# Four staged tiles, an earlier second rotary product and separate banks for turned queries at the opening of a latent-attention stage

## The chip, the core and the metric

The kernel runs on one core of a Trainium2 chip. The core has a matrix engine (TensorE, PE in the rows), a vector engine (VectorE, DVE), a scalar engine (ScalarE, ACT), a general engine (GpSimd, POOL), and a queue engine that issues transfers (SyncE, SP). Matrix results go to PSUM, which here is used as eight banks of 128 partitions by 512 words. The engines run their own instruction streams and wait for each other by semaphores. The metric is the device time of one execution in microseconds; the median of three runs counts.

## What is computed

A hybrid encoder layer over 512 + 1024 tokens, which the kernel holds as 12 tiles of 128 tokens: one input projection feeds retention heads and latent-attention heads, both are mixed by one output projection, and a mixture of experts follows. The part that matters here is latent attention, for 4 heads:

```python
qh = einsum(rmsnorm(cq, g_q), w_q_up)            # 256 -> 4 heads x (128 plain + 64 rotary)
qn, qr = qh[..., :128], rope(qh[..., 128:])
kvh = einsum(rmsnorm(ckv, g_kv), w_kv_up)        # 128 -> 4 heads x (128 keys + 128 values)
kn, vm = kvh[..., :128], kvh[..., 128:]
krr = rope(kr)                                   # one 64-wide rotary key for all heads
s = (qn . kn + qr . krr) * scale
mla_out = softmax(s) . vm
mix = concat(ret_out, mla_out); x = x + mix . w_out; x = x + moe(rmsnorm(x))
```

## The kernel before

The program has a projection stage (with the retention heads), the latent stage, a mix stage (output projection and routing) and an expert stage. Projection and latent stage stand in one block: each engine goes from one to the other without a barrier, as its own semaphores let it. The order of work on each engine is written out by hand. A barrier closes the block; the mix and expert stages follow, with their own transfers of expert weights.

All products are made in three passes: an operand is rounded to the matrix engine's format (the "upper" part, by ScalarE) and the remainder (the "rest" or "lower" part, by VectorE or GpSimd) is kept beside it.

**Tiles.** The projection stage writes each tile's normed latent (256 columns of cq, 128 of ckv, 64 of the rotary key) to scratch memory. The latent stage reads the tiles back: `load_tile(t)` on SyncE puts tile t into a stage buffer, `upper_tile(t)` on ScalarE makes the two rounded copies (lines 1045 and 1046), `lower_tile(t)` on GpSimd makes the three rests (lines 1053, 1055, 1057) and counts `s_clo`. There are three stage buffers, `t % 3`, so the load of tile 3 waits for the rests of tile 0. ScalarE does tiles 0 and 1 in the projection stage's list, then the square (line 650) and root (line 654, with a table load) of the last retention tile, then the rounding of the folded query weights (`take_m`, line 1455), then tiles 2 and 3. GpSimd does tiles 0 to 3, then the last product of the retention (line 357), tile 4, the write of the retention's last turned tile (line 361), tiles 5 to 11.

**TensorE's list at the opening**: folded query weights (24 products of 128x128), `rotary(0)` (the rotary query product of tiles 0 and 1), `values(0)` and `values(1)` (turn the rounded values and their rests of tiles 0 to 3, line 1252), `queries(0)`, `rotary(1)` (tiles 2 and 3), `queries(1)`, `turn_last` (the retention's last tile, line 381), `queries(2)`, `queries(3)`, `turn(0)` and `turn(1)` (turn the rotated queries, line 1309), `scores(0)`, `scores(1)`, and then a loop over 48 units (a unit is 128 queries of one head): scores of the unit after next, work set aside, transposes of the softmax weights (line 1354), and every fourth unit the product with the values.

**ScalarE and VectorE**: ScalarE rounds the queries (`take_queries`, line 1467), the rotated queries (`rot_hi`, line 1472) and copies the turned ones out (`take_turned`, line 1478, four halves for turns 0 and 1). VectorE makes the rests of values and queries (1627, 1632), rotates (`rotate`, lines 1647 to 1652, the sum in 1652) and makes the rests of the rotated queries (`rot_lo`, 1657). Then come the row maximum (1679, VectorE), the exponential (1512, ScalarE, with a table load before the first) and the normalisation (1690).

**Banks.** `ps[0]` and `ps[1]` are two pairs of banks for scores; before that the four queries use their four halves. `pt` is a pair of banks for turned things, `pz` and `po` are single banks. `side[0]` and `side[1]` are the second halves of `ps[0]` and `ps[1]`. Before the change `rotary(1)` writes `pz`, and both `turn(0)` and `turn(1)` write the two banks of `pt`.

Of the kernel before, what the change touches and what calls it, by code (L numbers as in the profile page):

```python
# [142 lines left out]
def phase_project(nc, block, sems, space, lat, x_all, x_turned_all, w_in, g_mix, g_q, g_kv, rope, ident_d, log_decay, gn_g, dist_d, index_d, span_d,  # L143
                  mid, mixT, w_cat):
    shared, absorb, ident = space.shared, space.absorb, space.ident
    with ExitStack() as ctx:
# [112 lines left out]
        def _(sp):  # L259
# [50 lines left out]
            for t in range(N):  # L310
# [9 lines left out]
                else:  # L320
                    sp.wait_ge(s_pq, N)
                    lat.load_weights(sp)
                    for i in range(3):
                        lat.load_tile(sp, i)
# [219 lines left out]
        def _(act):  # L544
# [177 lines left out]
            lat.upper_tile(act, 1)  # L722
# [261 lines left out]
class Latent:  # L984


    def __init__(self, nc, space, mid, w_cat, sem):
# [7 lines left out]
        self.stage = [words(f"c_late{i}", Space.KEYS + 4 * TOK + 512 * i, 512) for i in range(3)]  # L995
        self.s_absorb, self.s_w, self.s_whi, self.s_wlo = sem("absorb"), sem("w"), sem("whi"), sem("wlo")
        self.s_ct = [sem(f"ct{i}") for i in range(3)]
# [6 lines left out]

    def load_tile(self, sp, t):

        sp.wait_ge(self.s_cst, 16 * (t + 1))
        if t >= 3:
            sp.wait_ge(self.s_clo, t - 2)
        sp.dma_start(self.stage[t % 3], self.mid[t][:, M_CT:M_CT + 512]).then_inc(self.s_ct[t % 3], 16)  # L1010
# [29 lines left out]
    def upper_tile(self, act, t):  # L1040

        act.wait_ge(self.s_ct[t % 3], 16 * (t // 3 + 1))
        cols = slice(t * P, (t + 1) * P)
        x3 = self.stage[t % 3].rearrange("p (k i) -> p k i", k=4)
# [3 lines left out]
    def lower_tile(self, pool, t):  # L1048
# [3 lines left out]
        x3 = self.stage[t % 3].rearrange("p (k i) -> p k i", k=4)  # L1052
# [20 lines left out]
def phase_latent(nc, block, sems, space, lat, ahead, x_all, w_out, mixT, turn_last, take_last, bank_of_turned, bank_of_outputs):  # L1073

    with ExitStack() as ctx:
# [79 lines left out]
        def r_bank(n):  # L1155
            return (po[:], pz[:], side[0], side[1], side[0], side[1])[n]

        def turned(n, half):

            if n < 2:  # L1160
                return pt[:, half * 512:(half + 1) * 512]
            return pz[:] if half == 0 else side[n % 2]

        @block.sync
        def _(sp):
# [16 lines left out]
            for t in range(3, TILES):  # L1182
                lat.load_tile(sp, t)
# [42 lines left out]
        def _(pe):  # L1226
# [28 lines left out]
            def queries(g):  # L1255
# [3 lines left out]
                if g == 1:  # L1259
                    pe.wait_ge(s_vlo, 1)  # L1260
                elif g == 3:
# [12 lines left out]
            def rotary(n):  # L1274
# [3 lines left out]
                if n == 1:  # L1278
                    pe.wait_ge(s_vhi, 1)
                elif 2 <= n < 4:  # L1280
                    pe.wait_ge(s_qlo, 2 * n - 2)
                else:
                    if n:
                        pe.wait_ge(s_aev, 2 * n - 2)
# [9 lines left out]
            def turn(n):  # L1294
# [4 lines left out]
                elif n == 1:  # L1299
                    pe.wait_ge(s_aev, 2)  # L1300
                elif n == 2:
                    pe.wait_ge(s_turn, 2)
# [23 lines left out]
            def scores(u):  # L1326
# [5 lines left out]
                pe.wait_ge(s_qlo, g + 2 if u == 17 else g + 1)  # L1332
                pe.wait_ge(s_aev, 4 if s == 0 else 12)
# [81 lines left out]
            rotary(0)  # L1415
            bank_of_turned(pe)
# [3 lines left out]
            rotary(1)  # L1420
# [31 lines left out]
        def _(act):  # L1452
# [131 lines left out]
            split_tile(2)  # L1584
            split_tile(3)
            take_values(0)
            take_queries(0)
            rot_hi(0)
            take_queries(1)
            take_last(act)  # L1590
            take_queries(2)
            take_queries(3)
# [1238 lines left out]
```

## Time and profile before

| what | value |
|---|---|
| median of three runs | 1507.46 us (1506.25 to 1508.58) |
| the profiled execution | 1506.92 us |
| its span, first to last instruction | 1505.1 us |
| mean granted TensorE clock, as a share of 2.4 GHz | 0.974 |
| TensorE busy | 1395.8 us, 93% |
| VectorE, ScalarE, GpSimd busy | 72%, 57%, 27% |
| the opening of the latent stage | about 435 to 468 us |

Busy shares are averages over stages with different limits; a single stretch is read from the engines' instructions in order of time. There, a row gives the start, the duration, the engine, the line, what is written and read, and in brackets how long the engine stood idle before it and what ended that. On a busy engine the next instruction can start about 0.1 us before the one before it has ended. In the rows `pa` is PSUM, `shared`, `absorb` and `c_work` are working memory, `c_late` a stage buffer.

### The profile page before, as it was taken

How to read it: one execution, taken by the hardware profiler on the slowest of the kernel's cores; microseconds unless marked ns; L12 is line 12 of the kernel's file. 1: busy time of each engine (PE TensorE's matmuls, PEld its weight loads, DVE VectorE, ACT ScalarE, POOL GpSimd, SP SyncE). 2: the span in 40 equal slices, each digit the busy share in tenths (PEclk: the TensorE clock that was granted, in tenths of full speed). 3: DMA queues.
4: the chain of work that ended last, by engine and by line, in shares of the span. 5: the costliest groups of instructions: out<-in, count | busy, mean ns of one | idle time of the engine just before them, and what ended most of it. 6: DMA issues, size and time to landing. Idle time of an engine off the chain costs nothing.

```text
span 1505.1 us, 23102 instructions
## 1 busy us (share of the span) xinstructions
PE 1395.8 (93%) x8472; PEld 1153.2 (77%) x8472; DVE 1085.1 (72%) x1526; ACT 858.4 (57%) x1028; POOL 401.0 (27%) x282
## 2 busy tenths in 40 slices
PE   5999899999988999999999769999999999999993
PEld 3788788888877788787888558888888777777771
DVE  4766776344456777774666778999988888888875
ACT  5644344334446555453444447777777777777764
POOL 2000111111133000000122233666533333444431
PEclk9999999999999999999999879999999999999996
DMA  8344421222221110014667549999999999999987
GB/s 277 110 155 143 149 97 52 104 84 78 71 84 50 56 57 29 29 42 141 211 226 254 205 158 355 385 384 393 393 395 382 381 367 371 372 377 379 381 281 290
DMA packets 63242, 329.12 MB, mean 219 GB/s; under 512 B 11862, under 2 KB 18406, under 8 KB 50882
## 3 DMA queue, kind: packets, MB, share of 16 engines
q1 hardware_dynamic: 45906, 278.60, 48.8%
q0 software_dynamic: 17264, 49.56, 10.8%
q8 instruction: 45, 0.74, 0.2%
q14 instruction: 27, 0.22, 0.0%
HBM read 285.06 MB, written 51.80 MB: 224 GB/s over the span
## 4 chain that ended last, share of the span: by engine, by line
PE 28%; DMA 15%; issue 4%; DVE 3%; ACT 3%; SPq 0%; POOLq 0%; DVEq 0%; POOL 0%; ACTq 0%
PE acc L96 8%; DMA plain<-in_w_gate 8%; PE acc L98 8%; PE acc L97 8%; DMA odd_gate<-in_w_gate 3%; ACT shared L1864 2%; DMA plain<-in_w_down 1%; PE acc L2520 1%; PE acc L2068 1%; PE acc L2490 1%; DMA plain<-s_x_mid 1%; DMA s_x_mid<-plain 1%; DMA s_h_rows<-plain 1%; PE acc L2079 1%; DVE plain L2655 1%
## 5 line engine op out<-in xcount | busy, mean ns | idle before, releaser
L96 PE MATMUL acc<-shared,split 128*128 128x512 f32 x936 | 375.2, 401 | 6.1 <-DVE split L1869 3.5
L98 PE MATMUL acc<-shared,split 128*128 128x512 f32 x936 | 367.2, 392 | 0.0
L1869 DVE TENSOR_TENSOR even_lo<-plain,shared 128x4096 fp32r<-128x4096 f32 x48 | 211.7, 4421 | 6.8 <-ACT shared L1864 5.7
L96 PEld LDWEIGHTS acc<-shared,split 128*128 128x128 f32 x936 | 177.4, 189 | 42.7 <-DVE split L1869 3.7
L96 PE MATMUL pa<-shared,a_xT_hi 128*128 128x512 f32 (+1 forms) x480 | 192.5, 401 | 17.2 <-DVE a_w_lo L736 14.1
L98 PEld LDWEIGHTS acc<-shared,split 128*128 128x128 f32 x936 | 176.6, 189 | 38.0
L1864 ACT CAST shared<-plain 128x4096 fp32r<-128x4096 f32 x48 | 174.3, 3633 | 39.0 <-DMA plain<-in_w_up 15.1
L98 PE MATMUL pa<-shared,a_xT_lo 128*128 128x512 f32 (+1 forms) x480 | 185.9, 387 | 0.0
L97 PE MATMUL acc<-even_lo,split 128*128 128x512 f32 x384 | 150.6, 392 | 0.0
L1869 DVE TENSOR_TENSOR split<-odd_rest,shared 128x4096 fp32r<-128x4096 f32 x31 | 137.0, 4421 | 6.3 <-ACT shared L1864 6.1
L2385 POOL DMA_INDIRECT plain<-s_h_rows,plain x32 | 134.2, 4195 | 21.4 <-issue 12.0
L1864 ACT CAST shared<-odd_rest 128x4096 fp32r<-128x4096 f32 x31 | 112.6, 3633 | 27.2 <-DMA odd_rest<-in_w_up 15.3
L2394 POOL DMA_INDIRECT s_x_mid<-plain x30 | 48.3, 1612 | 272.5 <-DVE plain L2648 270.9
L96 PEld LDWEIGHTS pa<-shared,a_xT_hi 128*128 128x128 f32 x480 | 90.8, 189 | 36.9 <-issue 11.7
L97 PE MATMUL acc<-shared,split 128*128 128x512 f32 x304 | 119.1, 392 | 0.0
L97 PE MATMUL pa<-a_w_lo,a_xT_hi 128*128 128x512 f32 (+1 forms) x288 | 111.1, 386 | 0.0
L98 PEld LDWEIGHTS pa<-shared,a_xT_lo 128*128 128x128 f32 x480 | 90.8, 189 | 17.3
L97 PE MATMUL acc<-split 128*128 128x512 f32 x248 | 96.7, 390 | 0.0
L97 PEld LDWEIGHTS acc<-even_lo,split 128*128 128x128 f32 x384 | 72.9, 190 | 14.3
L1522 ACT CAST c_pT_hi<-pa 128x512 fp32r<-128x512 f32 x80 | 44.8, 589 | 64.7 <-PE pa L1354 61.6
L2418 POOL COPY plain<-plain 128x1 f32<-128x1 f32 x28 | 79.0, 2821 | 0.0
L97 PE MATMUL pa<-shared,a_xT_hi 128*128 128x512 f32 x192 | 74.9, 390 | 0.0
(352 smaller groups left out, 2757.2 us busy)
## 6 DMA issues: line engine op xcount, KB each, us to landing
plain<-in_w_gate SPq DMA_DIRECT2D x16, 2048.0 KB
plain<-in_w_up SPq DMA_DIRECT2D x16, 2048.0 KB
plain<-in_w_down SPq DMA_DIRECT2D x16, 2048.0 KB
odd_rest<-in_w_down SPq DMA_DIRECT2D x16, 2048.0 KB
odd_gate<-in_w_gate SPq DMA_DIRECT2D x16, 2048.0 KB, 20.4
odd_rest<-in_w_up SPq DMA_DIRECT2D x16, 2048.0 KB, 21.3
a_x_turned<-in_x_turned SPq DMA_DIRECT2D x24, 512.0 KB, 3.5
a_x_row<-in_x SPq DMA_DIRECT2D x12, 512.0 KB, 4.8
```

Source lines behind the costliest of these rows:

```text
L96: pe.matmul(out, st_hi, mv_hi, start=first, stop=False)
L97: pe.matmul(out, st_hi, mv_lo, start=False, stop=False)
L98: return pe.matmul(out, st_lo, mv_hi, start=False, stop=last)
L1522: nc.scalar.copy(pT3_hi[:, at:at + 4, j * P:(j + 1) * P], pt[:, c * 512:(c + 1) * 512].rearrange("p (k i) -> p k i", k=4)).then_inc(s_phi, 1)
L1864: eng.copy(self.w_hi[m], self.raw[half][m][:, 0:4096]).then_inc(self.s_whi[m], 1)
L1869: eng.tensor_tensor(self.w_lo[half][m], self.raw[half][m][:, 0:4096], self.w_hi[m].bitcast(F32), ALU.subtract).then_inc(self.s_wlo[m], 1)
L2068: ins = pe.transpose(pt[:, k * P:(k + 1) * P], x2[:, half, k:D:KD], ident[:])
L2079: ins = pe.matmul(pr[some, 0:NG + NE], hT[:, k * P + some.start:k * P + some.stop], w_r[:, k, :], start=k == 0, stop=k == KD - 1, tile_pos ...
L2385: pool.indirect_dma_start(out=xg[half][:], out_offset=None, in_=h_rows, in_offset=bass.IndirectOffsetOnAxis(ap=index, axis=0), bounds_chec ...
L2394: pool.indirect_dma_start(out=x_rows, out_offset=bass.IndirectOffsetOnAxis(ap=index, axis=0), in_=y_sb[half][:], in_offset=None, bounds_ch ...
L2418: nc.gpsimd.tensor_copy(gate[half], lists[:, n, 1:2].bitcast(F32)).then_inc(s_copied, 1)
L2490: ins = pe.transpose(px[:, k * P:(k + 1) * P], xg[half][:, k:D:KD], ident[:])
```

## The change

Three things in the opening of the latent stage.

First, four stage buffers in place of three: tiles 0 to 3 are loaded ahead, and ScalarE rounds tiles 1 to 3 before the retention's last square. Tiles 4 and on use three of the buffers in turn; tiles 4 to 7 move up or down in ScalarE's list.

Second, `rotary(1)` stands directly behind `rotary(0)` and writes the first bank of `ps[1]`; VectorE rotates it before the first query rests.

Third, `turn(1)` writes `pz` and `side[0]`, and waits for the value's and second query's readers in place of the copies of `turn(0)`. The scores wait only for the copies that they read.

```diff
@@ SyncE and ScalarE at the end of the projection stage
-                    for i in range(3):
+                    for i in range(4):
                         lat.load_tile(sp, i)
...
             lat.upper_rest(act)
-            lat.upper_tile(act, 1)
+            for t in range(1, 4):
+                lat.upper_tile(act, t)
             square_out(N - 1)
             root_out(N - 1)
@@ stage buffers
+    def staged(self, t):
+
+        return (t, 1) if t < 4 else ((t - 4) % 3, 2 + (t - 4) // 3)
+
     def load_tile(self, sp, t):
 
+        i = self.staged(t)[0]
         sp.wait_ge(self.s_cst, 16 * (t + 1))
-        if t >= 3:
-            sp.wait_ge(self.s_clo, t - 2)
-        sp.dma_start(self.stage[t % 3], self.mid[t][:, M_CT:M_CT + 512]).then_inc(self.s_ct[t % 3], 16)
+        if t >= 4:
+            sp.wait_ge(self.s_clo, t - 3 if t < 7 else t - 2)
+        sp.dma_start(self.stage[i], self.mid[t][:, M_CT:M_CT + 512]).then_inc(self.s_ct[i], 16)
@@ banks
         def r_bank(n):
-            return (po[:], pz[:], side[0], side[1], side[0], side[1])[n]
+            return (po[:], ps[1][:, 0:512], side[0], side[1], side[0], side[1])[n]
 
         def turned(n, half):
 
-            if n < 2:
+            if n == 0:
                 return pt[:, half * 512:(half + 1) * 512]
-            return pz[:] if half == 0 else side[n % 2]
+            return pz[:] if half == 0 else side[n % 2 if n > 1 else 0]
@@ TensorE's waits: queries, rotary, turn, scores
+                elif g == 2:
+                    pe.wait_ge(s_rot, 2)
...
-                if n == 1:
-                    pe.wait_ge(s_vhi, 1)
-                elif 2 <= n < 4:
+                if 2 <= n < 4:
                     pe.wait_ge(s_qlo, 2 * n - 2)
-                else:
-                    if n:
-                        pe.wait_ge(s_aev, 2 * n - 2)
+                if n == 2:
+                    pe.wait_ge(s_aev, 4)
+                elif n >= 4:
+                    pe.wait_ge(s_aev, 2 * n - 2)
...
                 elif n == 1:
-                    pe.wait_ge(s_aev, 2)
+                    pe.wait_ge(s_vhi, 1)
+                    pe.wait_ge(s_qlo, 2)
                 elif n == 2:
-                    pe.wait_ge(s_turn, 2)
+                    pe.wait_ge(s_aev, 3)
...
-                pe.wait_ge(s_qlo, g + 2 if u == 17 else g + 1)
-                pe.wait_ge(s_aev, 4 if s == 0 else 12)
+                pe.wait_ge(s_qlo, g + 2 if u == 17 else 3 if u == 1 else g + 1)
+                pe.wait_ge(s_aev, 2 * (j // 2) + h // 2 + 1 if s == 0 else 12)
@@ TensorE's list
             rotary(0)
+            rotary(1)
             bank_of_turned(pe)
             values(0)
             values(1)
             queries(0)
-            rotary(1)
             queries(1)
@@ ScalarE's list
             take_m(1)
-            split_tile(2)
-            split_tile(3)
+            split_tile(4)
             take_values(0)
+            rot_hi(0)
             take_queries(0)
-            rot_hi(0)
+            split_tile(5)
             take_queries(1)
             take_last(act)
+            rot_hi(1)
             take_queries(2)
+            split_tile(6)
             take_queries(3)
-            rot_hi(1)
-            split_tile(4)
-            split_tile(5)
             take_turned(0)
             take_turned(1)
-            split_tile(6)
             split_tile(7)
@@ VectorE's list
             take_values(0)
+            rotate(1)
             take_queries(0)
             rot_lo(0)
             take_queries(1)
-            rotate(1)
+            rot_lo(1)
             take_queries(2)
             take_queries(3)
-            rot_lo(1)
```

The instruction lists show the moves at three places. On ScalarE, from the end of the projection stage into the latent stage; first before (behind the rounding of tile 0), then after (behind that of tile 1; line numbers are about ten higher there):

```order
L1045 CAST shared<-c_late_56 128x2x128 [waits c_ct1]
L1046 CAST c_key_hi<-c_late_56 128x2x128
L650 ACTIVATE a_late_91<-pa 128x512 [waits a_rt,a_o]
L654 ACT_TABLE_LOAD
L654 ACTIVATE a_small<-a_small 128x8 [waits a_var]
L1451 UNCONDITIONAL_BRANCH
L1455 ACTIVATE shared<-pa 128x512 [waits c_m] x2
L1045 CAST shared<-c_late_57 128x2x128 [waits c_ct2]
L1046 CAST c_key_hi<-c_late_57 128x2x128
L1045 CAST shared<-c_late_55 128x2x128 [waits c_ct0]
L1046 CAST c_key_hi<-c_late_55 128x2x128
L1460 CAST c_v_hi<-pa 128x512 [waits c_v]
```

```order
L1052 CAST shared<-c_late_57 128x2x128 [waits c_ct2]
L1053 CAST c_key_hi<-c_late_57 128x2x128
L1052 CAST shared<-c_late_58 128x2x128 [waits c_ct3]
L1053 CAST c_key_hi<-c_late_58 128x2x128
L650 ACTIVATE a_late_92<-pa 128x512 [waits a_rt,a_o]
L654 ACT_TABLE_LOAD
L654 ACTIVATE a_small<-a_small 128x8 [waits a_var]
L1460 UNCONDITIONAL_BRANCH
L1464 ACTIVATE shared<-pa 128x512 [waits c_m] x2
L1052 CAST shared<-c_late_55 128x2x128 [waits c_ct0]
L1053 CAST c_key_hi<-c_late_55 128x2x128
L1469 CAST c_v_hi<-pa 128x512 [waits c_v]
```

Tiles 2 and 3 (stage buffers 57 and, after, 58) moved from behind the folded weights to before the square, and tile 4 (buffer 55) took their place.

On VectorE, from the sum of the first rotation to the rests of the rotated queries, before and after:

```order
L1652 TENSOR_TENSOR c_rot<-absorb 128x8x64 [waits c_turn]
L1627 CAST c_v_lo<-pa 128x512 [waits c_v]
L1632 TENSOR_TENSOR c_q_lo<-pa,c_q_hi 128x512 [waits c_qhi]
L1657 TENSOR_TENSOR c_rot<-c_rot 128x8x64 [waits c_rhi]
L1632 TENSOR_TENSOR c_q_lo<-pa,c_q_hi 128x512 [waits c_qhi]
L1647 TENSOR_TENSOR absorb<-pa,rope 128x512 [waits c_rot,c_r]
L1648 TENSOR_TENSOR absorb<-pa,rope 128x8x32
L1649 TENSOR_TENSOR absorb<-pa,rope 128x8x32
L1652 TENSOR_TENSOR c_rot<-absorb 128x8x64 [waits c_turn]
L1632 TENSOR_TENSOR c_q_lo<-pa,c_q_hi 128x512 [waits c_qhi] x2
L1657 TENSOR_TENSOR c_rot<-c_rot 128x8x64 [waits c_rhi]
```

```order
L1659 TENSOR_TENSOR c_rot<-absorb 128x8x64 [waits c_turn]
L1634 CAST c_v_lo<-pa 128x512 [waits c_v]
L1654 TENSOR_TENSOR absorb<-pa,rope 128x512 [waits c_rot,c_r]
L1655 TENSOR_TENSOR absorb<-pa,rope 128x8x32
L1656 TENSOR_TENSOR absorb<-pa,rope 128x8x32
L1659 TENSOR_TENSOR c_rot<-absorb 128x8x64 [waits c_turn]
L1639 TENSOR_TENSOR c_q_lo<-pa,c_q_hi 128x512 [waits c_qhi]
L1664 TENSOR_TENSOR c_rot<-c_rot 128x8x64 [waits c_rhi]
L1639 TENSOR_TENSOR c_q_lo<-pa,c_q_hi 128x512 [waits c_qhi]
L1664 TENSOR_TENSOR c_rot<-c_rot 128x8x64 [waits c_rhi]
L1639 TENSOR_TENSOR c_q_lo<-pa,c_q_hi 128x512 [waits c_qhi] x2
```

The second rotation moved from behind two query rests to directly behind the value rests.

On TensorE, the two turns of rotated queries and the first scores, before and after:

```order
L98 MATMUL pa<-shared 128x512
L1309 MATMUL pa<-ident,c_rot 128x128 [waits c_mlo,c_rlo]
L1309 MATMUL pa<-ident,c_rot 128x128 x7
L1309 MATMUL pa<-ident,c_rot 128x128 [waits c_aev,c_rlo]
L1309 MATMUL pa<-ident,c_rot 128x128 x7
L96 MATMUL pa<-c_key_hi,c_q_hi 128x512 [waits c_clo,c_zero,c_aev,c_qlo]
```

```order
L98 MATMUL pa<-shared 128x512
L1318 MATMUL pa<-ident,c_rot 128x128 [waits c_mlo,c_rlo]
L1318 MATMUL pa<-ident,c_rot 128x128 x7
L1318 MATMUL pa<-ident,c_rot 128x128 [waits c_qlo,c_vhi,c_rlo]
L1318 MATMUL pa<-ident,c_rot 128x128 x7
L96 MATMUL pa<-c_key_hi,c_q_hi 128x512 [waits c_clo,c_zero,c_aev,c_qlo]
```

The second turn waits for the readers of the value and query banks (`c_vhi`, `c_qlo`) where it waited for the copies of the first turn (`c_aev`).

## Rows read from the trace of the kernel before

**Rows 1.** Stretches: length, each engine's busy time (instructions), granted clock, DMA share, GB/s.

```profile
442.00:446.00 4.00, 0.56 (x5) 0.36 (x3) 3.21 (x6) 0.94 (x4) 3.60 (x7) 1.00 0.39 110
...
458.00:465.00 7.00, 6.20 (x19) 4.83 (x20) 0.69 (x1) 4.45 (x9) 5.12 (x10) 0.52 0.55 149
...
560.00:600.00 40.00, 40.00 (x209) 33.40 (x208) 28.93 (x44) 21.34 (x39) 0.00 (x0) 1.00 0.09 27
```

**Rows 2.** Chain of work that ended last, expert stage: start, duration, what.

```profile
1133.23 20.38 DMA plain<-in_w_gate
```

**Rows 3.** TensorE in order of time, the opening of the latent stage.

```profile
446.11 0.63 PE L1252 MATMUL pa<-ident,c_key_hi 128*128 128x128 f32 x4 [3.54 <-POOL c_key_lo L1057]
...
448.40 0.28 PE L96 MATMUL pa<-shared 128*128 128x256 f32 x1
...
449.83 0.40 PE L96 MATMUL pa<-shared 128*128 128x512 f32 x1
...
451.58 0.48 PE L96 MATMUL pa<-shared 128*128 128x512 f32 x1
...
454.44 1.03 PE L1309 MATMUL pa<-ident,c_rot 128*128 128x128 f32 x8
458.08 1.94 PE L1309 MATMUL pa<-ident,c_rot 128*128 128x128 f32 x8 [2.61 <-ACT c_qr L1478]
460.74 0.77 PE L96 MATMUL pa<-c_key_hi,c_q_hi 128*128 128x512 f32 x1 [0.72 <-issue]
...
464.99 0.40 PE L96 MATMUL pa<-c_key_hi,c_q_hi 128*128 128x512 f32 x1
...
467.59 0.60 PE L1354 MATMUL pa<-ident,c_work 128*128 128x128 f32 x4
```

**Rows 4.** ScalarE in order of time, same stretch.

```profile
437.82 0.39 ACT L1045 CAST shared<-c_late 128x256 fp32r<-128x256 f32 x1
...
438.42 0.60 ACT L650 ACTIVATE a_late<-pa 128x512 f32<-128x512 f32 x1
439.04 1.28 ACT L654 ACT_TABLE_LOAD   x1
440.33 0.30 ACT L654 ACTIVATE a_small<-a_small 128x8 f32<-128x8 f32 x1
...
456.86 0.58 ACT L1478 CAST shared<-pa 128x512 fp32r<-128x512 f32 x1
457.34 0.59 ACT L1478 CAST c_qr<-pa 128x512 fp32r<-128x512 f32 x1
...
461.88 1.28 ACT L1512 ACT_TABLE_LOAD   x1
464.05 0.69 ACT L1512 ACTIVATE c_work<-pa,c_nmax 128x512 f32<-128x512 f32 x1 [0.89 <-DVE c_nmax L1679]
```

**Rows 5.** GpSimd in order of time, rests of tiles 1 to 3.

```profile
440.22 0.45 POOL L1057 TENSOR_TENSOR c_key_lo<-c_late,c_key_hi 64x128 fp32r<-64x128 f32 x1
442.40 0.73 POOL L1053 TENSOR_TENSOR shared<-c_late,shared 128x256 fp32r<-128x256 f32 x1 [1.73 <-ACT c_key_hi L1046]
...
443.91 0.72 POOL L1053 TENSOR_TENSOR shared<-c_late,shared 128x256 fp32r<-128x256 f32 x1
...
445.51 0.45 POOL L1057 TENSOR_TENSOR c_key_lo<-c_late,c_key_hi 64x128 fp32r<-64x128 f32 x1
```

**Rows 6.** VectorE in order of time: sums of two rotations, row maximum.

```profile
444.09 1.15 DVE L1652 TENSOR_TENSOR c_rot<-absorb 128x512 f32<-128x512 f32 x1
...
452.65 0.68 DVE L1647 TENSOR_TENSOR absorb<-pa,rope 128x512 f32<-128x512 f32 x1
...
454.03 0.69 DVE L1652 TENSOR_TENSOR c_rot<-absorb 128x512 f32<-128x512 f32 x1
...
465.19 0.69 DVE L1679 TENSOR_REDUCE c_nmax<-pa 128x1 f32<-128x512 f32 x1 [1.18 <-PE pa L1343]
```

**Rows 7.** Loads of the tiles (line 1010), from issue to landing.

```profile
DMA to landing us min/median/max: 2.6/2.9/4.2
```

More of the change, by code:

```diff
@@ L994, in __init__ @@
                                     for i in range(2))
-        self.stage = [words(f"c_late{i}", Space.KEYS + 4 * TOK + 512 * i, 512) for i in range(3)]
+        self.stage = [words(f"c_late{i}", Space.KEYS + 4 * TOK + 512 * i, 512) for i in range(4)]
         self.s_absorb, self.s_w, self.s_whi, self.s_wlo = sem("absorb"), sem("w"), sem("whi"), sem("wlo")
-        self.s_ct = [sem(f"ct{i}") for i in range(3)]
+        self.s_ct = [sem(f"ct{i}") for i in range(4)]
         self.s_chi, self.s_clo, self.s_zero = sem("chi"), sem("clo"), sem("zero")
@@ L1040, in upper_tile @@
     def upper_tile(self, act, t):
-        act.wait_ge(self.s_ct[t % 3], 16 * (t // 3 + 1))
+        i, times = self.staged(t)
+        act.wait_ge(self.s_ct[i], 16 * times)
         cols = slice(t * P, (t + 1) * P)
-        x3 = self.stage[t % 3].rearrange("p (k i) -> p k i", k=4)
+        x3 = self.stage[i].rearrange("p (k i) -> p k i", k=4)
         self.nc.scalar.copy(self.cq_hi[:, :, cols], x3[:, 0:2, :])
@@ L1051, in lower_tile @@
         cols = slice(t * P, (t + 1) * P)
-        x3 = self.stage[t % 3].rearrange("p (k i) -> p k i", k=4)
+        x3 = self.stage[self.staged(t)[0]].rearrange("p (k i) -> p k i", k=4)
         self.nc.gpsimd.tensor_tensor(self.cq_lo[:, :, cols], x3[:, 0:2, :], self.cq_hi[:, :, cols].bitcast(F32),
@@ L1180, in keep_out @@
                              oT[g % 2].rearrange("p (t i) -> p t i", t=4)).then_inc(s_ost[g % 2], 16)
-            for t in range(3, TILES):
+            for t in range(4, TILES):
                 lat.load_tile(sp, t)
```

## The prediction

> **What bounds the kernel now.** The change touches one place: the opening of the latent-attention stage. I read the span in stretches first, then each engine's instructions in order of time around 435 to 470 us. Later in the same stage TensorE is busy for all 40.00 us of a 40 us stretch [rows 1], and the end of the program is held by expert weights arriving: one transfer in the chain that ended last takes 20.38 us [rows 2]. Neither runs beside the opening. All transfers of those stages are issued behind instructions that follow the opening, so time won in the opening should reach the end.
>
> In the opening TensorE is the engine that waits. It stands still 3.54 us before the first value transposes at 446.11, until GpSimd has the rests of tile 3; 2.61 us before the second pair of query transposes at 458.08, until ScalarE has emptied the banks of the first pair; and 0.72 us before the first scores at 460.74 [rows 3]. From 458.08 on its instructions are also slow: the eight transposes take 1.94 us where the eight at 454.44 took 1.03. The stretch 458 to 465 has a mean granted clock of 0.52, which is the 1.2 GHz level for nearly all of it; 442 to 446 has 1.00, the 2.4 GHz level [rows 1]. The first weights' transposes start at 467.59; from there on the order of work and its waits are those of before.
>
> **What the change does, step by step.** Times "after" are on the clock of the trace of before; up to 437.82 nothing differs.
>
> *Four tiles staged.* ScalarE now rounds tiles 1, 2 and 3 back to back from 437.82. A tile takes 0.60 (437.82 to 438.42 [rows 4]), so tile 3 is done at 439.7 and not past the retention square, the table load and the root. GpSimd's rests of tile 1 end at 440.22 + 0.45 = 440.67. The rests of tile 2 took 442.40 to 443.91 = 1.51, those of tile 3 443.91 to 445.51 + 0.45 = 445.96, so 2.05 [rows 5]; those 2.05 ran beside VectorE's rotary sum at 444.09, itself 1.15 where the same sum alone takes 0.69 at 454.03 [rows 6]. After, rests 2 and 3 follow at once, and that sum comes only at about 445.3, so I take 1.51 twice, less the 0.04 by which one instruction starts before the other ends: done at 443.70, which is **2.26 sooner** than 445.96. Both slowed, as rests 3 were, gives 443.7 + 2 x 0.54 and only 1.18 sooner: that is the other end. TensorE starts 0.15 after GpSimd, as at 446.11: 443.85. The cost is that the square, table load and root of the last retention tile come 1.20 later (two tiles), and with them the rounding of the folded query weights, done on VectorE by about 444.0. TensorE needs these weights for the first query product at 446.1: covered by 2 us. If the cover were gone the cost would be 1.2. Two more ScalarE tile pairs, 4 and 5, move in ahead of later takes. Their loads are issued when the rests of tiles 1 and 2 are done, at 437.9 and 440.7, and land in 2.6 to 4.2 us [rows 7], so by 442.1 and 444.9; ScalarE reaches tile 4 at 442.8 (the root at 440.33, two roundings of 512 columns, and the 1.20) and tile 5 behind the first query product, at 448.2. Tiles 6 and 7 have over 3 us of such slack. SyncE only issues one load earlier, in a queue that has nothing to issue then.
>
> *Second rotary product early.* It takes 449.83 - 448.40 = 1.43 [rows 3] in either place and waits for the same tile 3. From 446.11 to 454.44 TensorE worked through with no wait, 8.33 us, this product included. The same instructions from 443.85 reach the first query transposes at 452.18. What must hold: the second bank is read before the third query product writes over it. VectorE finishes the first rotation at 446.0 (2.07 from 452.65 to 454.03 + 0.69 [rows 6]), 446.5 if its sum is slowed again; the value rests, 0.6 like its other passes over 128x512, take it to 447.06; the second rotation ends at 449.13. TensorE comes to the third query product 454.44 - 451.58 = 2.86 before the transposes [rows 3], at 449.32. So there is 0.2 to spare less the 0.15 of a signal, and if the second sum is slowed by 0.46 too, the price is 0.4. Moving this rotation ahead makes the query rests later on VectorE; their readers are the transposes at 452.18 (the first rests of the rotation done by about 450.4, the second by 451.6), so that is covered.
>
> *Turned queries in own banks.* The second pair of transposes goes into banks that the rotations and second query took, free by 451.6. The wait of 2.61 goes away; at the full clock it takes 1.03, so scores could start at 452.18 + 2 x 1.03 = 454.24 where they started at 460.74. What is late next is ScalarE. It takes the fourth query from 452.38 on (0.20 behind the start of the transposes, an estimate for the end of the last product and the signal), then four halves of turned queries, five copies at 0.48 (456.86 to 457.34), one tile at 0.60, then the table load of 1.28 [rows 4]: 452.38 + 2.40 + 0.60 + 1.28 = 456.66. The row maximum is ready before that: a scores group takes 467.59 - 464.99 - 1.43 = 1.17, so 454.24 + 1.17 + 0.69 for a reduction of the same 128x512 input, as in the row at 465.19, gives 456.1 [rows 6]. The first exponential, 0.69 long, then ends at 457.36, and the third scores follow 0.25 behind (464.99 against 464.05 + 0.69): 457.61. The first weights' transposes come 467.59 - 464.99 = 2.60 later, at **460.21** where they stood at 467.59.
>
> The sum is 7.38 us: 2.26 from the tiles; 454.24 against 460.74 makes it 6.50 (the wait of 2.61, the wait of 0.72 and the slow clock); the rest from there to 467.59. The profiled execution took 1506.92 (span 1505.1), 0.54 under the median of 1507.46; 1506.92 - 7.4 = 1499.5, and on the median **1500.1 us**. The parts with one answer (waits that are already met, one more semaphore, the different stage buffer of each later tile) cost nothing.
>
> One rule speaks against the exponential's time. Rows show the table load at 439.04 taking 1.28 and the next instruction starting at 440.33, 0.01 behind it [rows 4]. The Trainium skill, "ScalarE: Activation LUTs", section "What ACT_TABLE_LOAD costs", states about 1.38 us of drain beside the 1283 ns load. This trace does not agree for the load at 439.04; by the page the exponential would be 1.4 later and the sum 6.0.
>
> **The rivals.**
> - *The exponential is later than reckoned.* Here ScalarE is the last to arrive, after a table load that before had 0.9 us of waiting behind it (461.88 + 1.28 against 464.05), so this trace doesn't show what directly follows that load. If the exponential starts 1.4 later, between that load's row and the 464.05, the gain is 6.0: 1501.5. Against it: the load at 439.04.
> - *Rests slowed and the second rotation late.* 1.1 lost of the 2.26, and 0.4 at the third query: gain 5.9, 1501.6. Against it: rests 2 of before ran at 1.51 beside VectorE's work on PSUM, which is also what stands beside them after.
> - *The clock still falls.* A spell like that of before lasts from 458.08 to about 464.99, 6.9 us at half speed, and costs 3.45 us where TensorE works through. Gain 3.9, 1503.5. For it: it fell after the idle of 2.61. Against it: it stayed at 1.00 through 442 to 446 [rows 1] with an idle of 3.54, and the gaps that stay are 1.3 us (446.11 - 3.54 = 442.57 to 443.85) and 1.2 us (456.4 to 457.6).
> - *Slower: the clock falls at one of these gaps and stays low into the units behind it.* Each us at half speed costs 0.5 where TensorE has no slack. The gain is gone after 14.8 us, and 0.2% is lost after 20.8. A spell of 22 us, three times that of before, gives 1511.1.
> - *The change doesn't do what it says, or the end doesn't move.* If a later stage kept its own time, say the weights' stream, the result is 1507.5. Against it: the stream of [rows 2] starts with instructions that stand behind the latent stage.
>
> **How the numbers follow.** Forecast 66%, later exponential 6%, slowed rests 10%, a spell of the clock 12%, end unmoved 4%, slower 2%. The likeliest gives 1500.1, with 1499.0 to 1501.2 of its own; the runs of before spread by 1.2 to either side. So 1498.0 at the low end; the high end takes in the bounds of the rests and the spell of the clock, 1503.5, to 1503.8. A measurement of this kernel tells about 0.2%, 3 us, from no change. All cases but the last two win over 3 us: faster 0.93 (a bad spell loses 1%), same 0.05, slower 0.02.
>
> **What would show it.** Right: the wait before the first transposes of values goes from 3.54 to about 1.3 and stands before a rotary product; no wait before the second query transposes; the granted clock of the stretch holds at 1.00; ScalarE's table load for the exponential follows its tile with no wait behind it; the first weights' transposes at 460 to 461. Wrong: TensorE waiting before the third query product, for the rotation; a GpSimd rest over 1.6; a stretch at 0.5; or that the transposes come 7 us sooner and the stage's end does not.

## The result, and the profile after

The changed kernel took 1499.78 us in the median of five runs (1496.44 to 1500.78), the kernel before 1506.25 in the same comparison (1503.25 to 1508.58). The ratio is 0.995 with a 95% interval of 0.9937 to 0.9963: 5.6 to 9.5 us less; the two medians differ by 6.5. The prediction was 1500.1, with 1498.0 to 1503.8. One execution of the kernel before, in the comparison behind the first four experiments below, took 2826.11 us and is in no median or ratio here.

The profiled execution after is the fastest of its five (1496.44, span 1494.6), so its span lies 10.5 us under that of before, which is more than the medians differ. I therefore compare parts of the span. Line numbers of the latent stage are 7 to 9 higher after (1252 is 1259, 1309 is 1318, 1354 is 1363, 1512 is 1521). TensorE after, same stretch as [rows 3] (start, duration, engine, line, what, idle before in brackets):

```profile
443.67 0.36 PE L96 MATMUL pa<-shared 128*128 128x256 f32 x1 [1.29 <-POOL c_key_lo L1064]
...
449.15 0.48 PE L96 MATMUL pa<-shared 128*128 128x512 f32 x1
...
452.00 1.91 PE L1318 MATMUL pa<-ident,c_rot 128*128 128x128 f32 x16
453.67 0.47 PE L96 MATMUL pa<-c_key_hi,c_q_hi 128*128 128x512 f32 x1
...
457.49 0.50 PE L96 MATMUL pa<-c_key_hi,c_q_hi 128*128 128x512 f32 x1 [1.26 <-ACT c_work L1521]
...
460.18 0.60 PE L1363 MATMUL pa<-ident,c_work 128*128 128x128 f32 x4
```

The wait before the values (3.54 in [rows 3]) is now 1.29 and stands before the second rotary product. The 16 transposes of both turns run on without a wait, 1.91 us in all, where the second eight alone took 1.94 behind a wait of 2.61. The first scores follow at once. One new wait has appeared, 1.26 before the third scores, for ScalarE's first exponential. The first weights' transposes stand at 460.18, in [rows 3] at 467.59.

The stretches that answer to [rows 1] (length, busy time of TensorE, weight loads, VectorE, ScalarE, GpSimd; then the granted clock, DMA share and GB/s):

```profile
442.00:446.00 4.00, 2.71 (x25) 2.53 (x23) 3.97 (x7) 1.43 (x5) 4.00 (x7) 1.00 0.34 110
458.00:465.00 7.00, 6.97 (x46) 6.00 (x45) 4.90 (x12) 3.14 (x11) 1.58 (x3) 1.00 0.15 41
```

The second stretch had a granted clock of 0.52 and has 1.00; taken microsecond by microsecond, the clock is 1.00 in the whole opening after.

ScalarE after (as [rows 4]): the retention square, now behind three tiles (in [rows 4] at 438.42); the tile ahead of the exponential, its table load, and the exponential itself, now with no wait before it.

```profile
439.46 0.59 ACT L650 ACTIVATE a_late<-pa 128x512 f32<-128x512 f32 x1
...
454.59 0.46 ACT L1052 CAST shared<-c_late 128x256 fp32r<-128x256 f32 x1
...
455.37 1.28 ACT L1521 ACT_TABLE_LOAD   x1
456.66 0.69 ACT L1521 ACTIVATE c_work<-pa,c_nmax 128x512 f32<-128x512 f32 x1
```

GpSimd after (as [rows 5]): the first rests of tile 2 and of tile 3, one more of tile 3 and the same form of tile 4; then VectorE after (as [rows 6]), the sums of both rotations. The rests of tiles 2 and 3 follow each other and take 1.53 and 1.52 (the next instruction, a retention product, stands at 443.49); those of tile 4, beside VectorE's first sum, are slowed to 2.02 (444.74 to 446.76), but TensorE doesn't wait for them; the second rotation's sum ends at 448.92, 0.23 before TensorE's third query product.

```profile
440.44 0.72 POOL L1060 TENSOR_TENSOR shared<-c_late,shared 128x256 fp32r<-128x256 f32 x1
...
441.97 0.72 POOL L1060 TENSOR_TENSOR shared<-c_late,shared 128x256 fp32r<-128x256 f32 x1
442.66 0.45 POOL L1062 TENSOR_TENSOR c_key_lo<-c_late,c_key_hi 128x128 fp32r<-128x128 f32 x1
...
445.43 0.90 POOL L1062 TENSOR_TENSOR c_key_lo<-c_late,c_key_hi 128x128 fp32r<-128x128 f32 x1
```

```profile
445.11 0.90 DVE L1659 TENSOR_TENSOR c_rot<-absorb 128x512 f32<-128x512 f32 x1
...
448.23 0.69 DVE L1659 TENSOR_TENSOR c_rot<-absorb 128x512 f32<-128x512 f32 x1
```

For the whole program I cut the span at three TensorE instructions: the last product of the retention's outputs (437.98 before, 437.79 after), the first weights' transposes, and the last product of weights with values in the latent stage. The first piece differs by 0.2, the **opening** is 29.61 before and 22.39 after, **7.22 less**; from there to the last value product it is 222.65 and 220.86, 1.79 less; and the rest of the program 814.86 and 813.56, 1.30 less. The last two pieces are not what the change was reckoned to touch, so the experiments had to say whether they belong to it.

### The profile page after: what moved, and what is told of

Read it like the earlier page. It is cut to its first block, busy times and chain, and to the rows that moved or that the text cites. A ratio compares the mean times of both kernels' runs of the same rounds, so it can differ in the third digit from the quotient of the medians.

```text
span 1494.6 us, 23102 instructions
## 1 busy us (share of the span) xinstructions
PE 1394.5 (93%) x8472; PEld 1152.7 (77%) x8472; DVE 1085.8 (73%) x1526; ACT 857.6 (57%) x1028; POOL 390.8 (26%) x282
## 4 chain that ended last, share of the span: by engine, by line
PE 32%; DMA 13%; issue 3%; DVE 3%; ACT 3%; SPq 0%; POOLq 0%; POOL 0%; DVEq 0%; ACTq 0%
PE acc L96 10%; PE acc L98 9%; PE acc L97 9%; DMA plain<-in_w_gate 8%; DMA odd_gate<-in_w_gate 3%; ACT shared L1871 2%; PE acc L2497 1%; PE acc L2527 1%; PE acc L2075 1%; DMA s_h_rows<-plain 1%; DVE split L1876 1%; PE acc L2086 1%; DVE plain L2662 0%; DVE plain L2700 0%; DMA plain<-s_h_rows,plain 0%
## 5 line engine op out<-in xcount | busy, mean ns | idle before, releaser
L2425 POOL COPY plain<-plain 128x1 f32<-128x1 f32 x28 | 74.6, 2664 | 0.0
```

The lines of the kernel that those rows point to most:

```text
L2425: nc.gpsimd.tensor_copy(gate[half], lists[:, n, 1:2].bitcast(F32)).then_inc(s_copied, 1)
```

## The experiments

Each run has one trace; the pieces are read in each as above. The first four were compared with the kernel before at a median of 1508.92, the next three at 1507.06; the last three are single executions (1508.61, 1506.84 and 1506.46) and have no ratio. The intervals of their ratios overlap, so the verdict on a part rests on the opening in its trace, and the whole time only says that it doesn't speak against it.

**One part alone: four staged tiles.** On the kernel before:

```diff
-                    for i in range(3):
+                    for i in range(4):
                         lat.load_tile(sp, i)
...
-            lat.upper_tile(act, 1)
+            for t in range(1, 4):
+                lat.upper_tile(act, t)
...
             take_m(1)
-            split_tile(2)
-            split_tile(3)
             take_values(0)
```

> The kernel before with the first part of the change alone: four stage buffers, tiles 1 to 3 rounded before the last square. I call opening the time from the start of the last product of the retention's outputs to the start of the first weights' transposes: 29.61 us before, 22.39 after. Theory (the parts add up, this one is worth the 2.26 of its wait): opening 27.3, the wait before the values 1.3, the wait before the second query transposes still about 2.6 with the clock falling behind it; whole time 0.15% under before. Rival (a wait won early is given back at the next wait, since ScalarE has as much to do before it): opening 29.3 to 29.6, time unchanged.

TensorE's waits in that kernel, and a stretch behind the second of them:

```profile
445.75 0.63 PE L1259 MATMUL pa<-ident,c_key_hi 128*128 128x128 f32 x4 [1.30 <-POOL c_key_lo L1064]
...
457.72 1.35 PE L1316 MATMUL pa<-ident,c_rot 128*128 128x128 f32 x8 [2.61 <-ACT c_qr L1485]
```

```profile
458.00:463.00 5.00, 4.28 (x16) 3.23 (x14) 0.62 (x1) 3.78 (x7) 4.31 (x9) 0.54 0.55 159
```

The opening is 27.39, where the theory has 27.3: the wait of 3.54 is 1.30, and nothing of that is given back, since the second wait is 2.61 as before. The clock fell behind it (0.54 over the 5 us). Time: 1502.93, ratio 0.996 (0.9946 to 0.9975).

**The tiles undone.** The changed kernel with three buffers; tiles 2 and 3 stand behind the folded weights again, and tiles 4 to 6 each move one place back in ScalarE's list.

```diff
-            for t in range(1, 4):
-                lat.upper_tile(act, t)
+            lat.upper_tile(act, 1)
...
             take_m(1)
-            split_tile(4)
+            split_tile(2)
+            split_tile(3)
             take_values(0)
...
```

> The changed kernel with three stage buffers again, tiles 2 and 3 rounded behind the folded weights, tiles 4 and 5 behind the first and third query, 6 and 7 before the first exponential. Theory: the wait for tile 3 is 2.25 longer again and one more tile of 0.6 stands before the exponential: opening 25.2, no wait before the second query transposes, clock at 1.00; time 0.3% under before. Rival (the later parts win only together with the tiles): opening near 29.

Its two waits, and the stretch behind the first:

```profile
449.44 0.55 PE L96 MATMUL pa<-shared 128*128 128x256 f32 x1 [3.53 <-POOL c_key_lo L1063]
...
466.52 0.50 PE L96 MATMUL pa<-c_key_hi,c_q_hi 128*128 128x512 f32 x1 [1.88 <-ACT c_work L1520]
```

```profile
450.00:455.00 5.00, 5.00 (x22) 4.81 (x22) 0.92 (x2) 1.10 (x2) 0.53 (x1) 0.50 0.21 52
```

The opening is 27.92, between the two expectations. No wait stands before the second turn, so the later parts do work without the tiles; but at the wait of 3.53 the clock fell to 0.50, which I hadn't expected (it was at 0.50 from 448.5 on, 0.9 us before the wait ended). From the rotary product to the first weights' transposes TensorE takes 17.91 us here, the wait of 1.88 left out, and 15.25 in the changed kernel, the wait of 1.26 left out: the spell cost 2.7. Time 1504.14, ratio 0.9963 (0.9949 to 0.9977).

**The banks undone.** The changed kernel with the second turn back in the banks of the first; everything else of the change stays.

```diff
-            if n == 0:
+            if n < 2:
                 return pt[:, half * 512:(half + 1) * 512]
...
                 elif n == 1:
-                    pe.wait_ge(s_vhi, 1)
-                    pe.wait_ge(s_qlo, 2)
+                    pe.wait_ge(s_aev, 2)
```

> The changed kernel with the second turn of queries back in the two banks of the first, waiting for ScalarE's copies of it. Theory: ScalarE is no longer behind with tiles at that place, so the wait is 1.0 and not 2.6; opening 23.3, clock at 1.00; time within 0.1% of the changed kernel. Rival (the banks carry the wait of 2.6 and the slow clock behind it): opening 26 to 27, the clock of the seven us behind it near 0.5.

```profile
457.09 1.06 PE L1317 MATMUL pa<-ident,c_rot 128*128 128x128 f32 x8 [0.87 <-ACT c_qr L1486]
```

The second turn waits 0.87 for ScalarE's copies, not 2.61, and no stretch of the opening is below a clock of 1.00. Opening 23.33. Time 1500.87, ratio 0.9942 (0.9928 to 0.9956). With the other two parts in place the banks are worth 0.94.

**The second rotary product put back.** Its bank, its semaphores and ScalarE's rounding of the rotated queries (`rot_hi(1)`) go back with it.

```diff
             rotary(0)
-            rotary(1)
...
             queries(0)
+            rotary(1)
             queries(1)
...
-            rotate(1)
             take_queries(0)
             rot_lo(0)
             take_queries(1)
-            rot_lo(1)
+            rotate(1)
             take_queries(2)
             take_queries(3)
+            rot_lo(1)
```

> The changed kernel with the second rotary product back between the first and the second query product, its bank, rotation and rests in their old places. Theory: the rests of the second rotation are late by 1.2 to 1.4 at the second query transposes; opening 23.6, clock at 1.00. Rival (the early product is what took away the wait of 2.6): opening 25 or more.

```profile
458.49 1.09 PE L1318 MATMUL pa<-ident,c_rot 128*128 128x128 f32 x8 [1.65 <-DVE c_rot L1664]
```

The second turn waits 1.65 for VectorE's rests, 0.25 to 0.45 more than I reckoned (beside GpSimd's rests of tile 5 and 6 VectorE's second sum took 1.07 and its rests 0.85, in [rows 6] the sum took 0.69), and the clock stays at 1.00. Opening 24.13. Time 1502.37, ratio 0.9959 (0.9945 to 0.9973). Here the second rotary product is worth 1.74 on top of the other two.

Second and third part don't add up to the gain. From the kernel with the tiles alone (27.39) to the changed one (22.39) the opening shortens by 5.00; undoing the banks costs 0.94, undoing the early product 1.74. The 2.32 that is left is lost in neither of these runs, and the rows point to something that both of them keep: ScalarE's new list, in which tiles 4 and 5 no longer stand ahead of the copies of the first turn, and the scores' new waits. ScalarE before, then with the banks undone:

```profile
455.12 0.62 ACT L1472 CAST c_rot<-c_rot 128x512 fp32r<-128x512 f32 x1
455.64 0.41 ACT L1045 CAST shared<-c_late 128x256 fp32r<-128x256 f32 x1
...
456.86 0.58 ACT L1478 CAST shared<-pa 128x512 fp32r<-128x512 f32 x1
...
460.05 0.59 ACT L1478 CAST c_qr<-pa 128x512 fp32r<-128x512 f32 x1 [0.27 <-PE pa L1309]
```

```profile
455.38 0.59 ACT L1475 CAST c_q_hi<-pa 128x512 fp32r<-128x512 f32 x1 [0.18 <-PE pa L98]
455.87 0.59 ACT L1486 CAST shared<-pa 128x512 fp32r<-128x512 f32 x1
```

Before, the rounding of the second rotated queries (455.12 to 455.64, 0.52) and two tiles (455.64 to 456.86, 1.22) stand between the fourth query and the copies of the first turn. With the banks undone these copies follow the fourth query at once. The 0.52 and the 1.22 make 1.74, which is the whole difference between the wait of 2.61 and that of 0.87: the 1.22 is ScalarE's list, the 0.52 the early product.

With the second rotary product put back, the banks had nothing to win. ScalarE's last copy of the first turn and VectorE's rests in that run:

```profile
457.50 0.59 ACT L1487 CAST c_qr<-pa 128x512 fp32r<-128x512 f32 x1
457.58 0.85 DVE L1664 TENSOR_TENSOR c_rot<-c_rot 128x512 f32<-128x512 f32 x1
```

The copy ends at 458.09, the rests at 458.43, so by these rows the second turn would have waited as long in the old banks. The wait of 0.72 before the first scores [rows 3] stands in all four traces with the old waits of the scores and in none of the eight with the new ones; before, these scores start 0.10 behind ScalarE's last copy of the second turn (460.05 + 0.59). The largest item is the clock: from the second turn to the first weights' transposes, waits left out, TensorE takes 8.80 us with the tiles alone and 6.10 with the second rotary product put back, so the spell behind the wait of 2.61 cost 2.7. No run has ScalarE's list or the scores' waits alone; what each would be worth by itself is not shown.

**The new wait: the table of exponentials loaded earlier.** On the changed kernel:

```diff
             take_m(1)
             split_tile(4)
+            nc.scalar.activation(total[:, 0:1], ident[:, 0:1], ACT.Exp)
             take_values(0)
```

> The changed kernel with one exponential of 128x1, whose result nothing reads, behind the rounding of tile 4, where ScalarE stands idle for 2.6 us; so the table of exponentials is loaded there. Theory (in the changed kernel ScalarE, with its table load, is the last to arrive at the first exponential): no table load before that exponential, the first row maximum becomes the last to arrive, opening 21.7 to 21.8 against 22.39, TensorE's wait before the third scores 0.6 and not 1.26. Rival (something else holds the third scores): opening stays at 22.4. On the whole time 0.04%, less than a measurement tells.

ScalarE (the load in its idle time, and the first exponential, which now waits 0.55 for the row maximum) and TensorE:

```profile
445.81 1.28 ACT L1594 ACT_TABLE_LOAD   x1
447.11 0.20 ACT L1594 ACTIVATE c_total<-ident 128x1 f32<-128x1 f32 x1
...
458.46 0.69 ACT L1521 ACTIVATE c_work<-pa,c_nmax 128x512 f32<-128x512 f32 x1 [0.55 <-DVE c_nmax L1687]
```

```profile
459.29 0.50 PE L96 MATMUL pa<-c_key_hi,c_q_hi 128*128 128x512 f32 x1 [0.50 <-ACT c_work L1521]
```

Opening 21.63, wait 0.50: ScalarE with its table load was the last to arrive in the changed kernel, as the prediction had it. At 445.81 the load is followed by the next instruction 0.02 behind it (447.11 against 445.81 + 1.28). Time 1497.63, ratio 0.9934 (0.9918 to 0.9949), with the changed kernel of the same comparison at 0.9948: its opening is 0.76 shorter than that of the changed kernel, while the intervals of the whole times overlap.

**The old wait: rests of tile 3 on VectorE.** On the kernel with the early table, `lower_tile(3)` moves from GpSimd's list into VectorE's, between the square's sum and the reciprocal, with a semaphore of its own.

```diff
-            for t in range(1, 4):
+            for t in range(1, 3):
                 lat.lower_tile(pool, t)
...
             spread(N - 1)
+            lat.lower_tile(dve, 3, nc.vector)
             normalise(N - 1)
```

> The one before with the three rests of tile 3 made by VectorE, between the square's sum and the reciprocal, while GpSimd makes those of tile 2. Theory: the wait before the second rotary product is gone or under 0.2, but VectorE is the next to be late, at the value rests and the second rotation, so that of 1.3 us only about 0.5 come through: opening 21.2. Rival (TensorE alone sets the pace from there): opening 20.4.

```profile
444.66 0.36 PE L96 MATMUL pa<-shared 128*128 128x256 f32 x1 [0.18 <-DVE c_key_lo L1074]
...
449.59 0.47 PE L96 MATMUL pa<-shared 128*128 128x512 f32 x1 [1.01 <-DVE c_v_lo L1645]
```

The wait before the rotary product fell from 1.30 to 0.18, but 1.01 came back before the second query product, for the value rests on VectorE (line 1645 there is 1627 of before). A further 0.17 was lost before the third query product, for the second rotation. Opening 21.90, 0.27 over the kernel with the early table: neither the theory (21.2) nor its rival (20.4) came; what the three instructions save at one wait, VectorE is late at the next two. Time 1499.14, ratio 0.9944 (0.9931 to 0.9958).

**The changed kernel again, and the kernel before again.**

> The changed kernel once more. Theory: opening 22.4, its waits of 1.3 and 1.3 again with the clock at 1.00 behind both; whole time about 0.5% under before. Rival (the clock falls by chance at waits of this length too): opening 24 to 26.

The opening is 22.39 again, to the hundredth; the waits are 1.30 and 1.26, the clock 1.00 throughout the opening. Time 1499.70, ratio 0.9948 (0.9933 to 0.9963).

> The kernel before once more, for its granted clock. Theory (which of the waits of 3.5, 2.6 and 1.8 us is followed by a slow spell differs from one execution to the next): the same waits as before, spells in other places, opening 28 to 32. Rival (the spells belong to the program): a spell behind the waits of 2.61 and 1.78 and none behind that of 3.54, opening 29.6.

```profile
448.18 0.63 PE L1252 MATMUL pa<-ident,c_key_hi 128*128 128x128 f32 x4 [3.54 <-POOL c_key_lo L1057]
...
460.15 1.94 PE L1309 MATMUL pa<-ident,c_rot 128*128 128x128 f32 x8 [2.61 <-ACT c_qr L1478]
```

```profile
448.05:450.05 2.00, 1.87 (x13) 1.73 (x14) 0.69 (x1) 0.59 (x1) 1.21 (x1) 1.00 0.48 130
...
460.05:462.05 2.00, 1.90 (x8) 1.57 (x8) 0.00 (x0) 0.58 (x1) 1.98 (x4) 0.50 0.38 42
```

Against the theory the opening is 29.61 again, the spell is behind the wait of 2.61 again and there is none behind that of 3.54; and, late in the stage, one behind a wait of 1.79 as in the first trace. That spoke for spells that belong to the program, so I put this to a test of its own.

**Do the slow spells belong to the program?** First the kernel with three buffers again:

> The changed kernel with three stage buffers, once more: in its first trace the clock fell behind the wait of 3.53 us, where the kernel before, with a wait of 3.54 there, kept it twice. Theory (where the clock falls belongs to the program and comes back in each execution, as in the two traces of before): the spell at the same place, opening 27.9. Rival (chance): opening 25.2 with no spell, or a spell elsewhere.

Its waits are those of the first trace to a hundredth (3.54 and 1.88); a stretch behind each:

```profile
449.00:452.00 3.00, 3.00 (x17) 2.99 (x17) 0.00 (x1) 0.47 (x1) 0.00 (x0) 0.60 0.21 79
464.00:468.00 4.00, 4.00 (x19) 3.76 (x20) 1.77 (x5) 0.49 (x2) 0.28 (x1) 0.63 0.41 125
```

The spells are not the same: a shorter one behind 3.54, and one behind the wait of 1.88 that had none in the first trace. The opening is 27.99 only because two short spells cost what one long one did (17.98 us from the rotary product to the first weights' transposes, the wait of 1.88 left out, where the first trace had 17.91). There is also the late spell, which its first trace didn't have. So the theory falls: the same program has its spells in different places in different executions, and that before showed the same ones twice was no proof.

Then the kernel before with tile 2 alone moved ahead:

```diff
             lat.upper_tile(act, 1)
+            lat.upper_tile(act, 2)
...
-            split_tile(2)
             split_tile(3)
```

> The kernel before with tile 2 alone rounded before the last square (its buffer is filled by then; three buffers, tile 3 where it was). Theory: GpSimd's rests of tile 3 now wait for ScalarE, done 0.9 to 1.1 sooner than before; opening 28.6, the wait of 2.61 still there with its slow spell; the spell at the wait of 1.78, 180 us later, which came in both traces of before and in no other, depends on how the waits fall in time and is gone. Rival (that late spell belongs to the order of the opening of before): it stays.

```profile
446.88 0.81 PE L1253 MATMUL pa<-ident,c_key_hi 128*128 128x128 f32 x4 [2.02 <-POOL c_key_lo L1058]
...
460.44 1.56 PE L1310 MATMUL pa<-ident,c_rot 128*128 128x128 f32 x8 [2.61 <-ACT c_qr L1479]
```

```profile
447.00:450.00 3.00, 3.00 (x12) 2.67 (x12) 2.21 (x2) 0.59 (x1) 0.97 (x1) 0.53 0.33 87
```

The rests of tile 3 came 1.5 sooner (wait 2.02, not 3.54), more than I reckoned. But the opening is 29.69, no shorter than before: a spell came behind the wait of 2.02, besides the one behind 2.61, and took the 1.5 back. The late spell is there as well, against the theory. A shorter wait won nothing here in the one trace taken.

**What the twelve traces say of the rest of the program.** The piece from the first weights' transposes to the last value product:

| trace | opening | to the last value product | rest of the program |
|---|---|---|---|
| before, before again | 29.61, 29.61 | 222.65, 222.55 | 814.9, 814.5 |
| tile 2 ahead | 29.69 | 222.51 | 812.1 |
| three buffers, again | 27.92, 27.99 | 221.01, 222.91 | 812.1, 814.4 |
| tiles only | 27.39 | 220.92 | 813.8 |
| second rotary product put back | 24.13 | 220.93 | 811.3 |
| banks undone | 23.33 | 221.00 | 813.9 |
| changed, again | 22.39, 22.39 | 220.86, 220.97 | 813.6, 814.8 |
| rests on VectorE | 21.90 | 220.99 | 814.4 |
| early table | 21.63 | 220.94 | 811.6 |

The middle piece has two values, 220.9 to 221.0 in eight traces and 222.5 to 222.9 in four. All traces have the same wait of 1.78 us (1.77 to 1.79) for VectorE's rests some 170 us into the piece; the four longer ones have a stretch at 0.50 behind it, and the eight others stay at 1.00. In the kernel before:

```profile
638.01 1.45 PE L1354 MATMUL pa<-ident,c_work 128*128 128x128 f32 x8 [1.78 <-DVE c_pT_lo L1702]
```

```profile
640.00:642.00 2.00, 2.00 (x6) 1.51 (x6) 1.65 (x3) 1.19 (x3) 0.00 (x0) 0.50 0.00 0
```

and after, with the same wait and a stretch behind it:

```profile
630.47 1.23 PE L1363 MATMUL pa<-ident,c_work 128*128 128x128 f32 x8 [1.78 <-DVE c_pT_lo L1709]
```

```profile
632.00:635.00 3.00, 3.00 (x19) 2.54 (x18) 2.96 (x6) 1.94 (x5) 0.00 (x0) 1.00 0.03 5
```

So 1.6 to 1.8 of the 10.5 us between the two profiled spans are this spell. It came in both traces of before and in neither of the changed kernel, but also in one trace of the three buffers and not in the other; whether the change makes it rarer stays open. The rest of the program spreads over 3.6 us in no order that follows the openings, and the 1.30 is inside that.

## Why the prediction was right, point by point

**The tiles, 2.26.** GpSimd's rests of tiles 2 and 3 took 1.53 and 1.52, not the 2.05 that they might have; TensorE started the rotary product 5.88 behind the last retention product where the values of before stood 8.13 behind it: 2.25. The part alone gave 2.22 in the opening. My sign of a GpSimd rest over 1.6 did come, for tiles 4 and 5 (2.02 and 2.04), and cost nothing. A slip: the loads of tiles 4 and 5 follow the rests of tiles 0 and 1, not of 1 and 2 as I wrote; the times given there are the right ones.

**The second rotary product.** The gapless stretch came out as reckoned: query transposes at 452.00 + 0.19 (the first piece is 0.19 shorter after) = 452.19, foreseen 452.18. The margin was as thin as I said: the second rotation ended at 448.92, TensorE needed it at 449.15. The part undone costs 1.74.

**The banks.** No wait before the second turn, as forecast. But the sum put the wait of 2.61, the wait of 0.72 and the slow clock all under this step, and that was the wrong owner: with the rest in place the banks are worth 0.94. The 0.72 went with the scores' waits, and 1.22 of the 2.61 with the two tiles that no longer stand ahead of ScalarE's copies, a move that I had booked only as a possible cost. The sum came out because all of it was changed at once.

**The exponential.** ScalarE is the last to arrive, by its table load. The next instruction starts 0.01 to 0.02 behind the load's end in three rows (440.33 behind 439.04 + 1.28 in [rows 4], 456.66 behind 455.37 + 1.28, 447.11 behind 445.81 + 1.28). The Trainium skill, "ScalarE: Activation LUTs", section "What ACT_TABLE_LOAD costs", states about 1.38 us of drain beside the load; these rows don't show it. The rows of before already bounded that rival: the first exponential started 0.89 behind the end of its load (461.88 + 1.28 to 464.05), and waited for the row maximum, so 1.4 was too long. The mis-sized term is the tile before the load: 454.59 to 455.37 is 0.78 where I took 0.60. Two smaller ones nearly cancel: the third scores follow the exponential by 0.14, not 0.25, and the weights' transposes follow them by 2.69, not 2.60. So the opening is 7.22 shorter and not 7.38.

**The clock.** The forecast that it holds was right in both traces of the changed kernel. My reason against a spell was not: I took it that before had kept its clock behind an idle of 3.54, so shorter ones would be safe. The three buffers fell behind the same wait twice, and tile 2 early fell behind 2.02. What can be said from the rows is less. From the opening to the last value product no spell began behind a wait of up to 1.65 us in these traces; the wait of 2.61 was followed by one in all four that have it, and those of 1.78 to 2.02 and of 3.5 went both ways. All twelve traces also have a wait of 2.87 to 2.90 at the start of the mix stage, with a spell in it or within 2 us behind it each time. Why the clock held twice behind the 3.54 of before stays open. The rival with a spell (1503.5) was priced too high: the spells at the waits of 3.53 and 2.61 cost 2.7 each, where I had 3.45.

**The number.** That the median came within 0.4 of the forecast is partly luck. I took 7.4 from 1507.46; the kernel before had 1506.25 in this comparison, and the medians differ by 6.5. The opening, 7.22 against 7.38, is the closer test of the working.

**The end moves with the opening.** From the first weights' transposes on, the changed kernel and the kernel before differ by little but the late spell up to the last value product (1.79, of which the spell is 1.6 or more), and by no more than the spread after it. The slower rival didn't come.

## What to carry to other kernels

At the seam of two stages, list each engine's instructions in order of time and shift them one by one by the durations that the trace has; on a gapless engine that was good to 0.02 us here, and the next bottleneck (a table load on the last engine) could be named before the run. Undo the parts one at a time as well as doing one alone, and then ask what every run still keeps: here that was a reordered list on a third engine, which no run undid by itself. And before a gain is put down to a change, cut the span into pieces: 3.1 of the 10.5 us between two profiles lay outside the opening.

## What the hardware did that I had not expected

The same wait is followed by a slow clock in one execution and not in another of the same program (1.88 us with three buffers; 1.78 us there too). So in this program a wait of this length cost its own time and, in some executions, a spell of some us at half speed: 2.7 us at the 3.53, some 1.6 behind the 1.78. A wait shortened from 3.54 to 2.02 won nothing in the one trace taken, because a spell came that had not come before.

VectorE's sum at 445.11, beside GpSimd's rests, took 0.90; at 448.23, where GpSimd stands idle, it took 0.69. GpSimd's rest at 445.43, beside the first of these sums, took 0.90 where the same form takes 0.45 at 442.66. Here both engines pay, as at 444.09 in [rows 6]. At the first rest of tile 1 in the kernel before GpSimd alone paid: it took 1.24, where that of tile 2 took 0.73 [rows 5], and VectorE's pass beside it 0.68, like its other passes over 128x512:

```profile
438.56 0.68 DVE L1036 SCALAR_TENSOR_TENSOR shared<-c_w_raw,shared 128x512 fp32r<-128x512 f32 x1
438.61 1.24 POOL L1053 TENSOR_TENSOR shared<-c_late,shared 128x256 fp32r<-128x256 f32 x1 [0.22 <-ACT c_key_hi L1046]
```
